# Summing the channels of 28 LayerNorms by three bf16 matmuls on pieces of the fp32 tile instead of one fp32 matmul

**Trace summary.** How to read it: one execution, slowest core, us unless ns; L and a number is a source line. 1 busy time by engine, 2 the same in 40 slices (tenths; PEclk the granted TensorE clock), 3 DMA queues, 4 the chain that set the end, 5 groups by cost and what they waited for, 6 DMA issues and landing times.

```text
span 2457.9 us, 32002 instructions; the slowest of 8 cores (2442.3 to 2457.9 us)
## 1 busy us (share of the span) xinstructions
PE 2378.0 (97%) x12178; PEld 1075.5 (44%) x12412; DVE 1533.2 (62%) x2372; ACT 1117.1 (45%) x1654; POOL 217.9 (9%) x410
## 2 busy tenths in 40 slices
PE   6988999999999999999999999999999999999997
PEld 2333444444444444444444444444444444444444
DVE  3457587279837982736873736755994599355255
ACT  4457564235534452454561644641635264524033
POOL 1000110000100010000000000001010001010100
PEclk9999999999999999999999999999999999999998
DMA  9996985454535454566654476654444435467654
GB/s 201 175 164 122 177 146 95 69 81 69 86 67 85 69 84 68 83 126 125 122 95 69 77 154 116 112 95 73 69 78 77 78 67 85 75 105 141 95 93 105
DMA packets 112456, 250.35 MB, mean 102 GB/s; under 512 B 12080, under 2 KB 55088, under 8 KB 112304
## 3 DMA queue, kind: packets, MB, share of 16 engines
q0 software_dynamic: 58464, 191.92, 47.5%
q1 hardware_dynamic: 53840, 56.38, 10.4%
HBM read 419.17 MB, written 16.78 MB: 177 GB/s over the span
## 4 chain that ended last, share of the span: by engine, by line
PE 81%; issue 12%; DMA 4%; POOL 1%; DVE 1%; ACT 0%; SPq 0%; POOLq 0%; DVEq 0%; ACTq 0%
PE ps L879 81%; DMA ud<-sb_ust 2%; POOL sb_wF L346 1%; DMA sb_wF<-wgu 1%; DMA sb_R<-x 1%; DMA sb_x<-ud 1%; DMA sb_wM<-win 1%; SPq L656 0%; POOL sb_wM L346 0%; DVE sb_R L455 0%; DVE sb_R L457 0%; DVE sb_hT L457 0%; ACT sb_xT L787 0%; DVE sb_hT L455 0%; DVE sb_lnS L424 0%
## 5 line engine op out<-in xcount | busy, mean ns | idle before, releaser
L879 PE MATMUL ps<-sb_xT,sb_wF 128*128 128x512 bf16 x5512 | 1225.6, 379 | 12.1 <-DMA sb_wF<-wgu 2.4
L879 PEld LDWEIGHTS ps<-sb_xT,sb_wF 128*128 128x128 bf16 x5632 | 549.6, 98 | 681.2 <-issue 21.4
L879 PE MATMUL ps<-sb_hT,sb_wF 128*128 128x512 bf16 x2575 | 575.8, 379 | 4.3 <-issue 1.3
L557 DVE TENSOR_TENSOR sb_hT<-ps,sb_sgF 128x512 bf16<-128x512 f32 x352 | 242.9, 690 | 467.6 <-PE ps L879 449.0
L555 ACT ACTIVATE sb_sgF<-ps 128x512 f32<-128x512 f32 x352 | 210.0, 597 | 556.9 <-PE ps L879 548.1
L879 PEld LDWEIGHTS ps<-sb_hT,sb_wF 128*128 128x128 bf16 x2640 | 256.5, 98 | 318.7 <-issue 12.7
L417 ACT ACTIVATE sb_lnX<-sb_R 128x512 f32<-128x512 f32 (+1 forms) x231 | 140.7, 614 | 353.9 <-DVE sb_R L536 204.2
L536 DVE TENSOR_TENSOR sb_R<-sb_R,ps 128x512 f32<-128x512 f32 (+1 forms) x264 | 176.9, 670 | 147.0 <-PE ps L879 145.3
L879 PE MATMUL ps<-sb_xT,sb_wM 128*128 128x512 bf16 x993 | 234.4, 391 | 35.1 <-ACT sb_xT L787 22.9
L346 POOL DMA_DIRECT2D sb_wF<-wgu x198 | 105.1, 531 | 1104.0 <-PE ps L879 1083.9
L482 ACT ACTIVATE sb_R<-sb_R,sb_cst 128x512 f32<-128x512 f32 (+1 forms) x256 | 196.8, 798 | 10.5 <-DVE sb_R L457 9.4
(11 more groups left out here) (85 smaller groups left out, 1298.4 us busy)
## 6 DMA issues: line engine op xcount, KB each, us to landing
sb_wF<-wgu POOLq DMA_DIRECT2D x198, 512.0 KB, 5.5
sb_wF<-wd POOLq DMA_DIRECT2D x120, 352.0 KB, 4.5
sb_x<-ud SPq DMA_DIRECT2D x192, 135.0 KB, 6.1
sb_wM<-win POOLq DMA_DIRECT2D x32, 512.0 KB, 7.5
sb_wM<-wout POOLq DMA_DIRECT2D x32, 512.0 KB, 6.5
ud<-sb_ust SPq DMA_DIRECT2D x64, 128.0 KB, 5.8
y<-sb_R SPq DMA_DIRECT2D x12, 512.0 KB, 8.6
sb_R<-x SPq DMA_DIRECT2D x8, 512.0 KB, 17.4
```

The lines of the kernel that those rows point to most:

```text
L557: S.op("dve", lambda e: e.tensor_tensor(out=hT[:, jj, h * NT:(h + 1) * NT], in0=ps[:, bu, :], in1=sgF[:, i, :], op=ALU.mult), reads=[("PS" ...
L879: r = self.e.matmul(*a, **k)
```

**Starting point.**

| what | before |
|---|---|
| time, median of 3 runs | 2465.84 us (2460.65 to 2467.89) |
| profiled execution, its own time | 2459.49 us |
| its span on the slowest core (core 4) | 2457.9 us |
| spans of the eight cores | 2442.3 to 2457.9 us |
| PE busy | 2378.0 us, 97% |
| weight loads (overlap PE) | 1075.5 us, 44% |
| DVE busy | 1533.2 us, 62% |
| ACT busy | 1117.1 us, 45% |
| granted TensorE clock, mean of core 4 | 0.991 |

**Reference program.**

```python
def layer_norm(x, g, b):                       # over the 1024 channels
    mu = jnp.mean(x, axis=-1, keepdims=True)
    xc = x - mu
    var = jnp.mean(xc * xc, axis=-1, keepdims=True)
    return xc * lax.rsqrt(var + 1e-5) * g + b

for i in range(4):
    if i % 2 == 0: mix = conformer_conv(x, ...)    # in-projection, GLU, causal 31-tap conv,
                                                   # a layer_norm, silu, out-projection
    else:          mix = multiscale_pool(x, ...)   # trailing means over 2, 4, 8, 16, a 256x256 matmul per group
    x = layer_norm(alpha * x + mix, ln1_g[i], ln1_b[i])
    x = layer_norm(alpha * x + swiglu(x, ...), ln2_g[i], ln2_b[i])
```

**Patch.** A flag `split` is given to `ln_finish`. With it, each of the two fp32 tiles is taken apart into three bf16 pieces: ScalarE casts the tile to bf16 (`hi`), VectorE subtracts that in place, ScalarE casts the rest (`mid`), VectorE subtracts again into bf16 (`lo`). Three bf16 matmuls with a bf16 matrix of 1/1024 then add the pieces up in one PSUM bank. The flag is set for 28 of the norms: the second norm of layers 0 to 2 (12) and of the last layer's first pair (2), the first norm after the pooling mixer (8), and the first norm after the convolution of layer 2 (4) and of layer 0's second pair (2). The others, the norm inside the convolution among them, keep the fp32 matmul. The scheduler takes the new operations with the durations written at them.

```diff
+        onesb = sb("onesb", [128, 128], BF16)
...
         def consts():
+            S.op("dve", lambda e: e.memset(onesb[:], 1.0 / D), writes=[("OB",)], dur=0.2, boost=BOOST)
...
-        def ln_finish(st, tiles, banks, out):
+        def pieces(t, tk):
+
+            i = flip("lnX")
+            p = lnX[:, i, :].bitcast(BF16)
+            hi, mid, lo = p[:, 0:NT], p[:, NT:NP], t.bitcast(BF16)[:, 0:NT]
+            S.op("act", lambda e: e.activation(out=hi, in_=t, func=AF.Copy), reads=tk, writes=[("LX", i)], dur=0.65)
+            S.op("dve", lambda e: e.tensor_tensor(out=t, in0=t, in1=hi, op=ALU.subtract),
+                 reads=tk + [("LX", i)], writes=tk, dur=DV)
+            S.op("act", lambda e: e.activation(out=mid, in_=t, func=AF.Copy), reads=tk, writes=[("LX", i)], dur=0.65)
+            S.op("dve", lambda e: e.tensor_tensor(out=lo, in0=t, in1=mid, op=ALU.subtract),
+                 reads=tk + [("LX", i)], writes=tk, dur=DV)
+            return (hi, mid, lo), ("LX", i)
+
+        def ln_finish(st, tiles, banks, out, split=False):
...
-            def mm(e):
-                e.matmul(ps[:, bm, 0:n], onesm, s_, start=True, stop=True)
-                return e.matmul(ps[:, bq, 0:n], onesm, q_, start=True, stop=True)
-            S.op("pe", mm, reads=sk + qk + [("C0",)], writes=[("PS", bm), ("PS", bq)], dur=1.75 * n / NT)
+            if split:
+                for t, tk, bk in ((s_, sk, bm), (q_, qk, bq)):
+                    three, pk = pieces(t, tk)
+
+                    def mm(e, three=three, bk=bk):
+                        ins = None
+                        for j in range(3):
+                            ins = e.matmul(ps[:, bk, :], onesb[:], three[j], start=(j == 0), stop=(j == 2))
+                        return ins
+                    S.op("pe", mm, reads=tk + [pk, ("OB",)], writes=[("PS", bk)], dur=3 * PE_MM)
+            else:
+                def mm(e):
+                    e.matmul(ps[:, bm, 0:n], onesm, s_, start=True, stop=True)
+                    return e.matmul(ps[:, bq, 0:n], onesm, q_, start=True, stop=True)
+                S.op("pe", mm, reads=sk + qk + [("C0",)], writes=[("PS", bm), ("PS", bq)], dur=1.75 * n / NT)
...
-            ln_finish(st, tiles, banks, ln2_out(q, L, part))
+            ln_finish(st, tiles, banks, ln2_out(q, L, part), L < DEPTH - 1 or q < 2)
...
-            ln_finish(bk["st1"], tiles, bk["ln"], ln1_out(q, L))
+            ln_finish(bk["st1"], tiles, bk["ln"], ln1_out(q, L), L > 0 or q > 1)
...
-            ln_finish(st, tiles, banks, ln1_out(q, L))
+            ln_finish(st, tiles, banks, ln1_out(q, L), True)
```

**Predicted.** The prediction took TensorE to bound the kernel where the change acts, from 280 to 2090 us. It summed 2465.8 - 11.4 (matmul gain) + 1 (new short waits) = 2455.4 us, and predicted 2455 us, range 2443 to 2468.

**Effect.** Run time stayed within half a per cent, down by 0.47%.

| what | before | after |
|---|---|---|
| time, median of 8 runs | 2464.11 us | 2452.73 us |
| profiled execution, its own time | 2459.49 us | 2454.41 us |
| its span, slowest core | 2457.9 us (core 4) | 2452.8 us (core 0) |
| DVE busy on that core | 1533.2 us, 62% | 1595.9 us, 65% |
| ACT busy on that core | 1117.1 us, 45% | 1169.5 us, 48% |

The ratio is 0.9953, with a 95% interval of 0.9937 to 0.9969: the kernel became faster, by 11.4 us in the medians (7.6 to 15.5 us by the interval). One of the eight executions before, of 2949 us, was in a slow state in which the cores of one die run at a lower clock; the ratio leaves it out.

A forecast was written before the change was run, and what follows sets the result against it.

The forecast's parts named there:

- TensorE bounds the kernel there, so a microsecond of matmul taken out should be a microsecond off the end: From 280 to 2090 us: TensorE, busy 99.2% and 99.3%, sets the time, so matmul time removed shortens the kernel equally.
- A gain of 0.41 us a norm, 11.4 us in all: At 28 norms: two fp32 matmuls, 1.72 us a norm, give way to six bf16 ones, 1.31 us.
- 1 us for new short waits: On TensorE: an allowance of 1 us added to the time, as the norm's longer chain should not reach it often.
- The sum over a tile starts about 2.6 us later than before, plus semaphores: In each changed norm's own chain: the added passes delay the sum about 2.6 us, beside the other pair's FFN.
- The rival, waits of 0.7 us at each of 56 sums and 2493 us: At in-order TensorE: extra passes hold up evictions or come late, costing 39 us, about 2493 us; chance of slower 0.15.

**Why the prediction was right.**

The forecast was 2455 us, 2443 to 2468, faster; measured are 2452.73 us and a ratio of 0.9953 (0.9937 to 0.9969). Of the 2.7 us between them, 1.7 us lies in the median before, 2465.84 us in the three runs known then and 2464.11 us in eight, and 1 us in the gain, forecast as 10.4 us and measured as 11.4 us. The gain is known only to 7.6 to 15.5 us, so that the medians agree to 1 us is partly luck, and the range also holds the time of no change. What carries the account below is the stretch between two landmarks, where the same work agrees to 0.2 us on all cores before the change.

**Main cause.** TensorE's work on each changed norm fell from 1.717 us (two fp32 matmuls) to 1.295 us (six bf16 matmuls), means over core 1, on an engine that waits for almost nothing in the stretch where the norms lie. From the first to the last down-projection matmul of the FFN, 1967.4 us became 1956.2 us on that core, 11.2 us less; 27 of the 28 changed norms lie there, 27 x 0.422 us is 11.4 us, and one sum that started late gave 0.2 us of it back. Putting one fp32 matmul back into each sum, with the new order of instructions and all the new passes kept, brought the kernel back to 2463.67 us (ratio to before 1.0003, 0.9986 to 1.0019) and that stretch to 1967.4 us.

**TensorE bounds the kernel there, so a microsecond of matmul taken out should be a microsecond off the end.** Right. With one of the three matmuls of each sum left out, in the same order of instructions, the kernel took 2439.72 us, 13.0 us less than the change, and the stretch fell by 10.6 us, where 54 matmuls are 11.7 us; the rest went into sums of three norms that then started late.

**A gain of 0.41 us a norm, 11.4 us in all.** The mechanism was right and the size a little small. An fp32 matmul with 512 columns takes 0.858 us from start to start, four times the 0.216 us of a bf16 one. By the Trainium skill, "FP8 and Floating Point Precision", section "TensorE Precision Notes", a true fp32 matmul makes four passes through the array; the trace agrees with its ratio of 4.0. So three bf16 pieces save one pass in four. The forecast took 0.219 us for a bf16 matmul, by dividing 15.54 us by the 71 records between two norms on core 4. That core's trace lacks records (5512 of the 5632 matmuls of the FFN's up-projection that core 1 shows): core 1 has 72 matmuls in the same 15.54 us, 0.216 us each. With 0.216 us, the gain is 0.42 us a norm and 11.8 us for 28.

**"1 us for new short waits."** Too large. In the kernel after, core 1 shows one late sum between the two landmarks: it starts 0.22 us behind its place, when the last of its pieces is ready. A variant without any of the passes (the matmuls read the upper halves of the fp32 words) took 2451.62 us, and its stretch, corrected by estimate for 32 missing convolution matmuls and for slower strided reads, is 0.5 us under that of the change; its order is another one too, so that the passes cost all of the 0.5 us is not shown.

**"The sum over a tile starts about 2.6 us later than before, plus semaphores."** Too short, without consequence. The passes of one norm, kernel after, core 0 (the change's passes are lines 438 to 442):

```profile
1016.85 0.63 ACT L438 ACTIVATE sb_lnX<-sb_lnS 128x512 bf16<-128x512 f32 x1
...
1018.32 0.68 DVE L439 TENSOR_TENSOR sb_lnS<-sb_lnS,sb_lnX 128x512 f32<-128x512 f32 x1
...
1019.94 0.62 ACT L441 ACTIVATE sb_lnX<-sb_lnS 128x512 bf16<-128x512 f32 x1
...
1020.59 0.69 DVE L442 TENSOR_TENSOR sb_lnS<-sb_lnS,sb_lnX 128x512 bf16<-128x512 f32 x1 [0.38 <-ACT sb_lnX L441]
```

From the first cast to the end of the tile's last subtraction it is 1020.59 + 0.69 - 1016.85 = 4.43 us, since the passes of both sums share the two engines with other work, and the first matmul starts at 1022.70, 5.85 us after the first cast. TensorE runs FFN matmuls of the other pair meanwhile (23 are recorded from 1017.51 up to the sum), so this delay has room.

**The rival, waits of 0.7 us at each of 56 sums and 2493 us.** It did not happen. The order of instructions puts the sums behind enough other matmuls: over the 111 recorded matmuls that read a fresh cast, PE's idle time on core 0 is 0.2 us in all, and on core 1, by starts, one of 54 sums came late, by 0.22 us.

**What to carry to other kernels.**

Where TensorE is busy all the time, an fp32 matmul has the price of four bf16 ones (0.858 and 0.216 us here), and three bf16 pieces buy back a quarter of it, if the engines that cut the pieces have free time and the matmul that needs them has enough other matmuls ahead of it in TensorE's order. Compare kernels on a stretch between two landmarks that hold the same work, checked by counts, rather than on the spans of the slowest cores: here it gave 11.2 us, where the two profiled spans gave 5.1 us. And before a price is taken by dividing a stretch by a count, look at the same stretch on another core, since records can be missing.

**What was not expected of the hardware.**

The start of the run, not the changed part, makes the cores differ: the first down-projection matmul starts between 335.6 and 351.8 us on the cores of the execution before, and between 335.7 and 359.2 us after, while the 1967 us that follow agree within 0.2 us on all cores before.

In the variant without the passes, whose matmuls read a bf16 operand with a step of 4 bytes, TensorE took 5% more: 0.227 us for 128x512 (0.68 us for three), where a dense row takes 0.216 us. By the Trainium skill, "SBUF — State Buffer", section "Door 1: The DMA port swizzle (why `[64,N]` ≈ `[32,N]`)", reads that hit a 16-byte line at least twice run at full bandwidth. With four elements on a line this read comes under that rule, so the measurement differs from it, by a little, and the measurement decides.
